# Attention in a two-block network: probabilities turned by a product with the diagonal of the inverse row sums

## The edit

DVE no longer scales the exponentials. It scales the identity matrix by the inverse sums, once for each head, to give a diagonal matrix `diag` of 128x128 (two pairs of two heads are held). The transposes become ordinary products: the unscaled exponentials are the stationary operand and `diag` is the moving one, so the result is transposed and scaled in one. In the first call `diag` lies in an unused part of the buffer `h1`; in the other two it is a new SBUF tile of 2 KB for each partition.

```diff
-def attention(k, pairs, prob, modulation=None, before=None):
+def attention(k, pairs, prob, modulation=None, before=None, spare=None):
...
         rinv = sb("rinv", [P, 4, 2])
+        diag = (spare if spare is not None else sb("diag", [P, 4 * P])[:, :]).rearrange("p (i h q) -> p i h q", i=2, h=2)
...
                         for t, (col, _) in enumerate(u["tiles"]):
-                            mm = pe.transpose(T[0:u["turn"], h * nt + t, 0:n], prob[i % NB][0:n, h, col:col + u["turn"]],
-                                              k.c("ident")[0:n, 0:n])
+                            mm = pe.matmul(T[0:u["turn"], h * nt + t, 0:n], prob[i % NB][0:n, h, col:col + u["turn"]],
+                                           diag[0:n, i % 2, h, 0:n], start=True, stop=True, skip_group_check=True)
                     mm.then_inc(turned.sem, 1)
...
                     for h in range(2):
-                        pr = prob[i % NB][0:n, h, 0:u["width"]]
-                        dve.tensor_scalar(pr, pr, rinv[0:n, i % 4, h:h + 1], None, ALU.mult).then_inc(probs.sem, 1)
+                        dve.tensor_scalar(diag[0:n, i % 2, h, 0:n], k.c("ident")[0:n, 0:n], rinv[0:n, i % 4, h:h + 1], None,
+                                          ALU.mult).then_inc(probs.sem, 1)
...
-        attention(k, pairs, prob)
+        attention(k, pairs, prob, spare=k.h1[:, NT2 - 1, D // 2:D])
```

## What the kernel has to compute

```python
s = q @ k.T + bias_or_decay          # masked with -inf or -1e30
p = softmax(s, axis=-1)              # some heads have one more "sink" column
o = p @ v
```

## The kernel as it stood

| what | value |
|---|---|
| time, median of 3 runs | 3421.02 us (3415.61 to 3421.44) |
| profiled execution, its own time | 3421.11 us |
| its span | 3419.3 us |
| PE (TensorE matmul) busy | 2957.0 us, 86% |
| DVE busy | 1163.5 us, 34% |
| ACT (ScalarE) busy | 617.7 us, 18% |
| attention stages in the span | about 645 to 702 us, 1518 to 1650 us, 2693 to 2792 us |

### Profiler output for the unedited kernel

The page is one execution under the profiler, slowest core; times in us unless marked ns, Lnnn a source line. Parts: engine busy times, 40 slices in busy tenths (PEclk is TensorE's granted clock), DMA queues, the critical chain, the costliest instruction groups (busy, mean ns, idle before and its releaser), DMA issues. The chain is left out here.

```text
span 3419.3 us, 37596 instructions
## 1 busy us (share of the span) xinstructions
PE 2957.0 (86%) x15824; PEld 1710.4 (50%) x15824; DVE 1163.5 (34%) x2490; ACT 617.7 (18%) x1268; POOL 18.5 (1%) x26
## 2 busy tenths in 40 slices
PE   6367759896999995999985999999959997899996
PEld 5246447645888443667552333333338764443342
DVE  1554322523333002747643012211156455112113
ACT  1200002412111004125332111111031443110000
POOL 0000000000000000000000000000000000000000
PEclk9687569898999997999987999999979997999998
DMA  3012221011222223115233888777731002899995
GB/s 132 13 46 116 87 111 62 25 57 54 74 74 74 89 74 63 50 65 207 81 129 129 348 331 326 308 304 296 307 92 63 26 14 86 331 421 421 421 421 246
DMA packets 95097, 561.74 MB, mean 164 GB/s; under 512 B 24624, under 2 KB 25136, under 8 KB 29904
## 3 DMA queue, kind: packets, MB, share of 16 engines
q1 hardware_dynamic: 92272, 549.89, 41.3%
q0 software_dynamic: 2656, 9.44, 0.8%
HBM read 554.05 MB, written 5.24 MB: 164 GB/s over the span
## 5 line engine op out<-in xcount | busy, mean ns | idle before, releaser
L2373 PE MATMUL ps<-ring,xsL 128*64 128x512 f32 x1536 | 343.0, 597 | 11.7 <-ACTq L195 7.6
L1603 PE MATMUL ps<-hT,ring 128*128 128x264 f32 x1408 | 313.5, 386 | 2.5 <-PEq L288 2.5
L1603 PEld LDWEIGHTS ps<-hT,ring 128*128 128x128 f32 x1408 | 267.4, 190 | 48.4 <-issue 2.7
L2373 PEld LDWEIGHTS ps<-ring,xsL 128*64 128x64 f32 x1536 | 108.3, 137 | 240.2 <-issue 218.7
L2536 DVE TENSOR_TENSOR hidL<-hidL,ps 128x1024 f32<-128x1024 f32 x16 | 19.5, 1221 | 516.0 <-PE ps L2381 312.1
L302 PE MATMUL ps<-hT,ring 128*128 128x264 f32 x640 | 145.9, 392 | 24.1 <-DMA ring<-in_w 20.2
L1568 PE MATMUL ps<-ring,actT 128*128 128x512 f32 x352 | 154.2, 601 | 7.0 <-PEq L1591 7.0
L2373 PE MATMUL ps<-ring,htL 128*64 128x512 f32 x616 | 142.3, 613 | 7.1 <-issue 3.8
L302 PEld LDWEIGHTS ps<-hT,ring 128*128 128x128 f32 x640 | 123.2, 193 | 46.9 <-DMA ring<-in_w 20.9
L2030 PE MATMUL ps<-tokens_a,ring 128*128 128x384 f32 x416 | 137.7, 493 | 4.6 <-PEq L383 4.6
L2566 ACT ACTIVATE hidL<-ps 128x1024 f32<-128x1024 f32 x16 | 16.4, 1024 | 603.3 <-PE ps L2381 366.9
(11 more groups left out here) (509 smaller groups left out, 4135.7 us busy)
## 6 DMA issues: line engine op xcount, KB each, us to landing
ring<-in_w_exp SPq DMA_DIRECT2D x269, 1024.0 KB, 10.3
ring<-in_w SPq DMA_DIRECT2D x73, 1024.0 KB, 4.8
tokens_b<-in_w_exp SPq DMA_DIRECT2D x67, 1024.0 KB, 9.3
ring<-in_w_mod SPq DMA_DIRECT2D x48, 1024.0 KB, 4.9
h<-in_w_exp SPq DMA_DIRECT2D x16, 1024.0 KB, 15.2
tokens_a<-in_w_exp SPq DMA_DIRECT2D x16, 1024.0 KB, 16.0
lent<-in_w_exp SPq DMA_DIRECT2D x16, 1024.0 KB, 17.5
h<-in_x SPq DMA_DIRECT2D x2, 2048.0 KB, 8.3
```

Of the source, the lines that this page charges most:

```text
L1603: mm = pe.matmul(k.ps[:, 4 * (j % 2) + 2 * gv + h, 0:HALF1], w(c_), hT[:, c_, h * HALF1:(h + 1) * HALF1], start=c_ == 0, stop=c_ == KD - 1 ...
L2373: mm = pe.matmul(ps[HD * par:HD * par + HD, bank + half, :], lhsL(kk, par), weights(kk)[:, half, par, :], start=kk == 0, stop=kk == KD - 1 ...
```

## A guess before measuring

The prediction took TensorE to set the pace in the attention stages. It summed 4 to 6 us less from lighter DVE work and 0 to 4 us more from weight loads to about 3 us less, 3418 us, range 3409 to 3427 us.

## Timing with the edit

| what | before | after |
|---|---|---|
| median | 3419.19 us (4 runs, 3415.61 to 3421.44) | 3487.35 us (4 runs, 3486.65 to 3494.78) |
| span of the profiled execution | 3419.3 us | 3484.9 us |
| PE busy, records | 2957.0 us, x15824 | 3030.0 us, x16472 |
| DVE busy | 1163.5 us | 1136.8 us |
| ACT busy | 617.7 us | 617.0 us |

The change makes the kernel slower by 68.2 us between the medians, a ratio of 1.0199. The engine totals already name the place: 73.0 us more on TensorE and 648 more records (16472 less 15824), and 648 is the number of tiles that are turned.

The account below looks back on a forecast made before the run.

Parts of the forecast that it names:

- TensorE's work stays about the same: Attention-stage turning on TensorE: products cost about what transposes do (118 against 133 ns); only first weight loads add 0 to 4 us.
- DVE gets lighter, and little of that is on the path: Normalisation on DVE: a pair saves about 0.5 us, some 40 us over 80 pairs, little of it on the path.
- the gain of 4 to 6 us: Attention stages: time saved by lighter DVE work, 2 us from one kind of wait and 2 to 4 us from another.
- the wait for the scaling: TensorE waiting for DVE's normalisation, 2.7 us in four waits over the whole span; gain put at 2 us.
- the wait for the row minima: TensorE waiting before scores; minima start earlier only where normalisation makes DVE late; gain put at 2 to 4 us.
- The longer weight load: TensorE turning: 55 ns unhidden at all 648 tiles, 36 us, about half if waits absorb it; slower by over 0.2%: 0.15.

## Afterwards

### Why the prediction was wrong

**The main cause.** A float32 product of a 128x128 tile with 128 columns runs on TensorE as two records, where a transpose in transpose mode runs as one. TensorE was already busy for 86.95 of 90 us in the third attention call, so there was little idle time to take the second record in. 648 tiles are turned, so 648 records were added: 15824 to 16472 on TensorE. The three attention calls grew by 71.3 us, 0.110 us for each added record. With the transposes of the kernel before turned into ordinary products with the identity, and nothing else changed, the kernel took 3487.96 us; the changed kernel took 3487.35 us and the kernel before 3419.19 us. With the transpose mode alone put back into the changed kernel it took 3420.6 us. So the kind of TensorE instruction is the whole of the loss, within the intervals of these runs.

**"TensorE's work stays about the same": this step failed.** The prediction compared an ordinary float32 product elsewhere in the kernel, at 60.3/512 = 118 ns, with a transpose at 24.5/184 = 133 ns, and found no difference. It divided by records and took them for products. The trace before holds the means to see it. Every tile that is transposed is later multiplied with the values, once, so both lines stand for 648 operations in the source. The transposes had 184 + 172 + 172 + 120 = 648 records. The products with the values, in the trace of the kernel before (count, ns min/median/max, times):

```profile
L522 PE MATMUL ps<-probT,va x640: 272/273/324, 1525.9 to 2786.2; 128*64 128x128 f32 x160
...
L522 PE MATMUL ps<-probT,vb x416: 272/273/324, 1545.5 to 2791.6; 128*64 128x128 f32 x139
...
L522 PE MATMUL ps<-probT,v x240: 204/273/323, 660.1 to 701.6; 128*64 128x128 f32 x80, 16*64 16x128 f32 x32, 16*64 16x16 f32 x8
```

have 640 + 416 + 240 = 1296 records, two for each product. The price of one record was about right and so was TensorE's place on the path; the term of the sum was 648 records too small. With it, 648 records at the 0.118 us that the prediction had itself worked out are 76 us, and the three attention calls grew by 71.3 us together.

**DVE gets lighter, and little of that is on the path: right, with the sizes too large.** The scaling of 128 columns took 284 ns, where 280 had been estimated. The saving was smaller than the 40 us of the prediction, which took a median near 530 ns for every scaling: the 160 scalings took 68.8 us before, 430 ns each, since the narrow pairs are quicker, and 38.1 us after. DVE's busy time as a whole fell by 26.7 us. With the transpose mode put back and only the lighter DVE left of the change, the ratio to the kernel before was 1.0007 (0.9997 to 1.0017), so the gain of 4 to 6 us that was booked for it was too large: at most about 1 us of it fits the interval. Of its two parts, the wait for the scaling was put at 2 us and fell from 2.7 to 2.1 us in that kernel's trace; the wait for the row minima was put at 2 to 4 us and fell from 28.2 to 27.0 us. This second mistake is small beside the first.

**The longer weight load, named as the way to the slow side with 3440 us: the wrong mechanism.** With every transpose of the kernel before issued twice, the weight loads stayed at 141 ns and the kernel still took 3488.13 us. The load of a product is 51 ns longer (192 ns). Yet for one pair of heads with ten tiles the loop took 5.16 us with products and 5.06 us with doubled transposes, and the three calls 379.6 and 376.3 us: 3.3 us for the longer loads, where the prediction feared up to 36.

**What the Trainium skill says of it.** The page "TensorE: Matmul & The Clock Gate", section "Terms", says that on trn2 the transpose mode is "4× faster for FP32". The page does not say than what. Against an ordinary product the trace agrees in the direction but not in the size, and the measurement decides: from the start of the first of ten tiles to the start of the work behind them it is 1.24 us as transposes and 2.43 us as products, a factor of 2.0. The page "FP8 and Floating Point Precision", section "TensorE Precision Notes", says that a true float32 product takes four passes through the array. The trace shows two records for each product and cannot show passes within one. The first of the two statements points to a product dearer than a transpose; the size comes from the records.

**What stays open.** That one product call becomes two records is shown: with the calls alone replaced, one for one, the 184 records over one of the buffers became 368. Why it does is not: no kernel ran the same product in another number format, so the link to float32 was not tried. Nor is a record's price the same for every form: the products with the values are 20 records for ten tiles too, and take 1.31 us where the turning takes 2.50. Their weights have 64 columns, and they alternate between two heads that write to different halves of the PSUM partitions; which of this makes them cheaper was not tried. The 5.7 us by which the stages outside the attention calls were shorter in the trace after lie in code that the change does not touch; no run was made to explain them, and the runs of the kernel before alone differ by 5.8 us (3415.61 to 3421.44).

### What to carry to other kernels

Before a row prices an operation, count that operation in the source and divide: if the trace has two records for each, the price is two records of that form. Before a step of another engine is folded into the engine that sets the pace, ask whether the form of that engine's instruction changes, and price the new form; here some 27 us of DVE's work, nearly all of it off the path, were exchanged for 71 us on TensorE. To check such a fold, change the form of the instruction alone and leave the data as they were.

### What was not expected of the hardware

An extra record lengthens the loop of the third call by 0.104 us when it is a repeated transpose and by 0.114 us when it is the second record of a product (ten of them took the loop from 4.02 us to 5.06 and 5.16 us). So a transpose repeated to no purpose costs nearly as much as the second record of a product; the kernel with every transpose issued twice took 3488.13 us, and the one with every transpose made a product 3487.96 us. The weight load, 192 ns long against 141, hides almost wholly in a batch of equal records, since ten tiles took 2.50 and 2.40 us.
